# Rotary half swap of the q and k tiles: a stream shuffle on VectorE against a product with a permutation matrix on TensorE

### Which function is being tuned?

```python
def partial_rope(t, cos, sin):
    half = ROT_DIM // 2          # ROT_DIM = 16
    t1, t2, tp = t[..., :half], t[..., half:ROT_DIM], t[..., ROT_DIM:]
    return jnp.concatenate([t1 * cos - t2 * sin, t2 * cos + t1 * sin, tp], axis=-1)

h = rmsnorm(x, g_pre_mix[l])
z = h @ w_in[l]
qa, ka, va, qd, kd, vd, ga, gb = jnp.split(z, cuts, axis=-1)
qa = partial_rope(qa.reshape(B, S, 2 * DA_HEADS, DA_HEAD_DIM), cos, sin)
ka = partial_rope(ka.reshape(B, S, 2 * DA_HEADS, DA_HEAD_DIM), cos, sin)
...
qd = partial_rope(qd.reshape(B, S, DIL_HEADS, DIL_HEAD_DIM), cos, sin)
kd = partial_rope(kd.reshape(B, S, DIL_HEADS, DIL_HEAD_DIM), cos, sin)
```

### What does the change do?

The shuffle on VectorE is taken out. ScalarE copies each finished q/k tile from PSUM to `raw` in SBUF (two buffers), TensorE multiplies it by the 128x128 permutation matrix `swap` (already loaded in the kernel before) into bank 6 or 7, and VectorE's multiplications and addition follow as before. The swap of tile n is issued behind the matmuls of tile n+1 (those of tiles 0 and 1 behind tile 4, of 2 and 3 behind tile 5, of 4 and 5 behind tile 6); the last one stands alone behind tile 27's. ScalarE's copies stand ahead of its `hi_to` calls in the loop.

```diff
--- before.py
+++ after.py
@@ -122,7 +122,6 @@
 
 NORMS = ["g_pre_ffn1", "g_post_ffn1", "g_pre_mix", "g_post_mix", "g_pre_ffn2", "g_post_ffn2", "g_mix_2",
          "g_ffn_2", "g_final_2"]
-HALVES = [r + 8 if r < 8 else r - 8 if r < ROT else r for r in range(32)]
 TWO_PI = 2.0 * math.pi
 ROUND = 1.5 * 2.0 ** 23
 PI1 = 6.28125
@@ -334,7 +333,7 @@
         rope_arg, rope_sin = sem("rope_arg"), sem("rope_sin")
         silu_ready, act_ready = sem("silu_ready"), sem("act_ready")
         act_gated, act_hi = sem("act_gated"), sem("act_hi")
-        qk_ready = sem("qk_ready")
+        raw_copied, swapped, qk_ready = sem("raw_copied"), sem("swapped"), sem("qk_ready")
         v_copied, gate_copied = sem("v_copied"), sem("gate_copied")
         da_scores, da_nbias, da_exp, da_mixed = sem("da_scores"), sem("da_nbias"), sem("da_exp"), sem("da_mixed")
         da_turned, da_tcopied, da_out, ot_ready = sem("da_turned"), sem("da_tcopied"), sem("da_out"), sem("ot_ready")
@@ -690,6 +689,10 @@
 
 
             for n in range(28):
+                act_e.wait_ge(chunk_done, START["qk"] + n + 1)
+                if n >= 2:
+                    act_e.wait_ge(swapped, n - 1)
+                A(raw[:, n % 2, :], qk_bank(n)[:, 0:T], ACT.Copy).then_inc(raw_copied, 1)
                 hi_to(START["qk"] + n + 5)
                 between(n)
 
@@ -1135,9 +1138,8 @@
                     V.tensor_scalar(small[:, 176:192], pl, -RG_C, None, ALU.mult).then_inc(sp_ready, 1)
 
             for n in range(28):
-                dve.wait_ge(chunk_done, START["qk"] + n + 1)
+                dve.wait_ge(swapped, n + 1)
                 straight = qk_bank(n)[:, 0:T]
-                link(V.stream_shuffle(ps[:, 6 + n % 2, 0:T], straight, HALVES))
                 link(V.tensor_tensor(straight, straight, rope_c, ALU.mult))
                 link(V.tensor_tensor(rot[:, n % 2, :], ps[:, 6 + n % 2, 0:T], rope_s, ALU.mult))
                 V.tensor_tensor(qk[:, n, :], rot[:, n % 2, :], straight, ALU.add).then_inc(qk_ready, 1)
@@ -1765,6 +1767,14 @@
             ffn(0, START["ffn1"])
             spread_rstd(1)
 
+            def swap_tile(n):
+                pe.wait_ge(raw_copied, n + 1)
+                if n >= 2:
+                    pe.wait_ge(qk_ready, n - 1)
+                if n == 0:
+                    pe.wait_ge(r_kept, 2)
+                M(ps[:, 6 + n % 2, 0:T], swap, raw[:, n % 2, :], start=True, stop=True).then_inc(swapped, 1)
+
             def between(n):
 
                 if n == 8:
@@ -1802,8 +1812,10 @@
                     pe.wait_ge(qk_ready, n - 3 if n in (6, 7) or n > 9 else n - 7)
                 tile(START["qk"] + n, qk_bank(n)[:, 0:T], h_real).then_inc(chunk_done, 1)
                 for m in range(turned, min(turned + 2, n)):
+                    swap_tile(m)
                     between(m + 1)
                     turned = m + 1
+            swap_tile(27)
 
             pe.wait_ge(flt_k, 12)
             pe.wait_ge(qk_ready, 26)
```

### What did one profiled run look like?

How to read it: one execution, slowest core, us unless ns; L and a number is a source line. 1 busy time by engine, 2 the same in 40 slices (tenths; PEclk the granted TensorE clock), 3 DMA queues, 4 the chain that set the end, 5 groups by cost and what they waited for, 6 DMA issues and landing times.

```text
span 1907.3 us, 38388 instructions
## 1 busy us (share of the span) xinstructions
PE 1831.6 (96%) x14362; PEld 1758.0 (92%) x14362; DVE 1173.6 (62%) x2116; ACT 841.8 (44%) x1283; POOL 952.9 (50%) x385
## 2 busy tenths in 40 slices
PE   8999999999999999999999999899999999999998
PEld 7999997787989999987998999899999999999998
DVE  4666575574426565647662999899985555544344
ACT  4344532454454445568334455444433333333443
POOL 2566575742456666430004788400018888883442
PEclk8999999998999999899998999999999999999999
DMA  6555453521335555343454455434335555555553
GB/s 242 166 185 187 138 177 120 189 91 54 127 106 186 184 185 172 111 144 111 144 169 163 158 186 180 150 127 129 123 125 184 175 173 174 174 183 167 186 187 110
DMA packets 83906, 297.66 MB, mean 156 GB/s; under 512 B 10244, under 2 KB 12709, under 8 KB 83558
## 3 DMA queue, kind: packets, MB, share of 16 engines
q1 hardware_dynamic: 81376, 290.49, 46.2%
q10 hardware_dynamic: 2438, 5.89, 0.8%
HBM read 295.30 MB, written 1.05 MB: 155 GB/s over the span
## 4 chain that ended last, share of the span: by engine, by line
PE 78%; DVE 15%; issue 3%; POOL 2%; ACT 1%; DMA 0%; DVEq 0%; POOLq 0%; SPq 0%; ACTq 0%
PE ps L1625 21%; PE ps L1626 20%; PE ps L1627 20%; PE ps L2114 2%; PE ps L1822 2%; PE ps L1655 2%; POOL ring_lo L484 2%; DVE arena L1471 2%; DVE peer_split L1556 1%; PE ps L1674 1%; DVE ring_lo L1021 1%; PE ps L1675 1%; DVE arena L1423 1%; PE ps L1789 1%; PE ps L1996 1%
## 5 line engine op out<-in xcount | busy, mean ns | idle before, releaser
L1627 PE MATMUL ps<-h_hi,ring_lo 128*128 128x256 f32 (+1 forms) x2432 | 686.0, 282 | 0.0
L484 POOL TENSOR_TENSOR ring_lo<-ring,peer_split 128x1024 fp32r<-128x1024 f32 x176 | 439.8, 2499 | 377.3 <-ACT peer_split L593 371.9
L1627 PEld LDWEIGHTS ps<-h_hi,ring_lo 128*128 128x128 f32 x2432 | 465.0, 191 | 0.0
L484 POOL TENSOR_TENSOR ring_lo<-ring,main_hi 128x1024 fp32r<-128x1024 f32 x113 | 285.2, 2524 | 233.1 <-ACT main_hi L593 225.2
L484 POOL TENSOR_TENSOR ring_lo<-ring,more_hi 128x1024 fp32r<-128x1024 f32 x87 | 226.8, 2607 | 321.0 <-ACT more_hi L593 315.9
L593 ACT ACTIVATE peer_split<-ring 128x1024 fp32r<-128x1024 f32 x256 | 270.2, 1056 | 234.8 <-PE ps L1627 234.7
L1625 PE MATMUL ps<-peer_split 128*128 128x256 f32 x1024 | 290.7, 284 | 15.1 <-DVE peer_split L1556 12.6
L1625 PE MATMUL ps<-h_hi,peer_split 128*128 128x256 f32 x1024 | 292.8, 286 | 3.5 <-POOL ring_lo L484 2.0
L1626 PE MATMUL ps<-h_lo,peer_split 128*128 128x256 f32 x1024 | 289.0, 282 | 0.0
L1626 PE MATMUL ps<-peer_split 128*128 128x256 f32 x1024 | 288.7, 282 | 0.0
L1627 PE MATMUL ps<-peer_split,ring_lo 128*128 128x256 f32 x1024 | 287.4, 281 | 0.0
(11 more groups left out here) (352 smaller groups left out, 3810.2 us busy)
## 6 DMA issues: line engine op xcount, KB each, us to landing
ring<-in_stream SPq DMA_DIRECT2D x550, 512.0 KB, 3.3
arena<-in_decay ACTq DMA_DIRECT2D x1, 1536.0 KB
x<-in_x SPq DMA_DIRECT2D x4, 256.0 KB, 5.6
arena<-in_keys ACTq DMA_DIRECT2D x1, 1024.0 KB, 7.6
out<-h SPq DMA_DIRECT2D x4, 256.0 KB, 2.3
aux<-in_dft ACTq DMA_DIRECT2D x1, 816.0 KB
aux<-in_idft ACTq DMA_DIRECT2D x1, 768.0 KB
arena<-in_mask ACTq DMA_DIRECT2D x1, 768.0 KB, 6.9
```

The lines of the kernel that those rows point to most:

```text
L484: nc.gpsimd.tensor_tensor(ring_lo[:, c % NS, :], ring[:, c % NS, :], hi_part(c).bitcast(F32), ALU.subtract).then_inc(lo_pool, 1)
L1627: return M(out, w_lo, parts[0], start=False, stop=stop, skip_group_check=True)
```

### What were the times without the change?

| | |
|---|---|
| median of 3 runs | 1909.07 us (1908.35 to 1910.17) |
| the profiled execution | 1909.07 us, span 1907.3 us |
| mean granted TensorE clock | 0.975 of full speed |
| TensorE (PE) busy | 1831.6 us, 96% |
| VectorE (DVE) busy | 1173.6 us, 62% |
| ScalarE (ACT) busy | 841.8 us, 44% |
| GpSimd (POOL) busy | 952.9 us, 50% |
| the chain that ended last, by engine | PE 78%, DVE 15%, issue 3%, POOL 2%, ACT 1% |

### What was predicted before the run?

The prediction took TensorE to bound the kernel where the change acts. It summed 12.3 + 1.2 + 0.3 + 0.5 = 14.3 us of added time, forecasting 1923.4 us, slower by 0.75%, with a range of 1920.5 to 1927 us.

### Faster or slower?

Run time went up by 0.62%.

| | kernel before | changed kernel |
|---|---|---|
| executions of the first comparison, median | 1908.35 us (5: 1900.28 to 1910.17) | 1918.29 us (5: 1916.06 to 1921.98) |
| ratio, 95% interval | | 1.0062 (1.004 to 1.0086) |
| a second comparison, on another occasion, median | 1902.94 us (17: 1899.02 to 1908.2) | 1919.71 us (6: 1913.58 to 1923.85) |
| ratio, 95% interval | | 1.0085 (1.0065 to 1.0104) |
| profiled execution, span, granted clock | 1909.07 us, 1907.3 us, 0.975 | 1919.21 us, 1917.4 us, 0.975 |

The change makes the kernel slower.

The account below looks back on a forecast made before the run.

Parts of the forecast that it names:

- TensorE bounds this stage, so taking the shuffle off VectorE brings little: q/k projection: TensorE busy for all 10.00 us of each 10 us; removing 0.43 us shuffles for 28 tiles brings little back.
- Each product costs 0.438 us, 12.3 us in all: TensorE's q/k stream: 28 added plain f32 128x256 swap products, 0.438 us each, all on the path, 12.3 us.
- 1.2 us at tile 6: Early q/k projection: tile 6 waits for tile 2's bank, whose swap is issued only after tile 5; estimated 1.2 us.
- 0.3 us for the last copy: End of the q/k loop: the last swap waits for ScalarE's copy of the last tile, about 0.3 us.
- 0.5 us at the dilated values: Start of the dilated values: they wait for the last rotation, which begins a tile later less three shuffles; 0.5 us.
- the products slip into gaps, and VectorE's shorter work pays for them: q/k projection: hidden products and shorter VectorE waits nearly cancel 14.3 us; 1910.5 us, no change; chance 0.03 within 0.2%, 0.02 faster.

### Why the prediction had the main cost right and the time wrong

The main cause of the measured slowdown is stated first: 28 plain f32 products of 128x256 stand in a stream of TensorE that had no gap. The stage meant here runs from the first low product of the q/k projection's first four tiles to the first product of the value projections; it took 95.5 us before and 109.1 us after. With the 28 products left out, and the copies and the later rotations kept, it took 97.3 us: the products are 11.8 us of it, 0.42 us each. Of the other 1.8 us the rows show 1.5 us as waits of TensorE, 1.08 us early in the stage and 0.44 us at its end; some 0.3 us no row is put down to.

**"TensorE bounds this stage, so taking the shuffle off VectorE brings little": right.** TensorE was busy in all of every 10 us there before, and in all but 1.1 us of the stage after. VectorE's busy time fell from 1173.6 to 1154.4 us and nothing of that showed in the stage: adding 28 products to the kernel before, with the shuffle kept, made the stage 107.3 us long, and the changed kernel, without the shuffle, needs 1.8 us more than that.

**"Each product costs 0.438 us, 12.3 us in all": right, 4% high.** The row it was taken from is the busy time of another group of such products, in which each run also counts the drain of the pipeline behind it. In the chain of waits a product takes 0.43 us, and the stage grew by 0.42 us for each, 11.8 us in all. The Trainium skill, in "FP8 and Floating Point Precision", section "TensorE Precision Notes", says that true FP32 needs four passes through the array. Four passes of 256 columns, at one column for each cycle of 2.4 GHz, would be 0.427 us, an estimate; the trace agrees, with 0.43 us. A product in the rounded format stands 0.118 us behind the one before, 3.6 times less.

**"1.2 us at tile 6, 0.3 us for the last copy": right.** Tile 6 needs a bank whose swap is issued late, and TensorE waited 1.08 us there; the last product waited 0.44 us for ScalarE's copy. **"0.5 us at the dilated values" (the second value projection, which needs the last rotated tile): not there.** The value projections start and end 39.1 us apart in both kernels. The prediction set the later rotation against a TensorE that is "over a microsecond later" and left the 12 us of added products out of that lateness. TensorE came to the dilated values 14.4 us later than before, and VectorE's last rotation ended only 8.1 us later, so 6.4 us lay between them. Some of that distance is luck: VectorE's chain of small operations ahead of the last two rotations took 15.5 us in the first trace of the changed kernel and 22.1 us in the first of before, for a reason that was not traced. The wait did appear, 1.5 us long, when the products were left out, as TensorE then arrives earlier.

**The sum was 14.3 us, the stage grew by 13.6 us. The step that failed is the last one: adding that to one level of the kernel before (1909.07 us) and giving the end a range of 1920.5 to 1927 us, as if only the terms of the sum were uncertain.** No term was there for the granted clock. The changed kernel came out at 1918.29 us, below the range.

- The level of before was high, and this alone is enough for the miss. Its first three executions had a median of 1909.07 us, the profiled one at a mean granted clock of 0.975; 17 later ones have 1902.94 us and 7 more 1903.4 us, at a median clock of 0.977. 1902.94 + 13.6 = 1916.5 us, and even the predicted 14.3 us on that level would have given 1917.2 us, 1.1 us from the measured 1918.29 us. The changed kernel had no such shift: its two medians are 1918.29 and 1919.71 us. Why the first executions of before had less clock is open.
- The first pair of traces showed a smaller difference than the stage, for another reason. The changed kernel's lag shrank from 14.3 us at the end of the value projections to 9.9 us behind the dilated attention. TensorE's clock lay at 1.2 GHz for about 10 us there before, and for about 3 us after, which is worth about 3.4 us of the 4.4; the last 1.0 us is not traced. That does not come with the change each time: a second trace of the changed kernel had 10 us at half clock in the same place, kept its 14 us over a second trace of before, and a second comparison gave a ratio of 1.0085 instead of 1.0062. Behind the value projections, the eight traces of five kernels have between 1526.4 and 1535.1 us left, the kernel before 1530.8 to 1534.3 us and the changed one 1530.1 and 1534.0 us.

Most of the scatter of the changed kernel's executions is clock. Of 22 executions the fastest took 1910.52 us at a mean granted clock of 0.979 and the slowest 1926.62 us at 0.971; time times clock is 1870 us for both. Over all 22 the times have a standard deviation of 3.9 us, and time times clock one of 1.2 us. For the kernel before (24 later executions) it is 2.3 and 1.8 us, so less than half of its scatter is clock. The mean of time times clock is 1859.2 us for these 24 and 1872.1 us for 28 executions of the changed kernel: 12.9 us at full clock, an estimate of the change's cost over the whole kernel that a drop of the clock hardly moves, beside the stage's 13.6 us. The Trainium skill, in "TensorE: Matmul & The Clock Gate", Part 1, "What's actually happening", says that the window in which the monitor behind the clock gate watches the engine runs freely and is not reset when a kernel starts, so the point of the change of clock varies from run to run. That fits the two lengths of the drop in one program; no trace here shows the monitor itself.

**The strongest way to the other side, "the products slip into gaps, and VectorE's shorter work pays for them": refuted.** With each product issued twice the stage grew by another 11.3 us; about 0.9 us of the added 12 us filled the two waits, and no more than that was hidden. Why the dilated drop was short in some traces (one of the changed kernel, products left out, products doubled) and long in others, and whether the kernel before can have the short one, stays open: in its three traces it was always long.

### What carries over to other kernels?

Where the profile shows TensorE full, ask what a data movement put on it takes in its stream, here 0.42 us for a plain f32 128x256 product, and what waits it brings, here 1.5 us; freeing another engine paid nothing here. Read the price from the distance between records in the stream, not from a group's busy sum. Compare a changed stage from landmark to landmark (it repeated to 0.1 us here), and the end only over many executions of both kernels: in a single pair of traces 4.4 us of a lag of 14.3 us were gone behind a stretch with a shorter clock drop. When a time is forecast, let the range hold the scatter of the kernel before as well as the error of the sum.

### What did the runs show of the hardware?

TensorE stayed at half clock for 10 us in which it was busy throughout (in the stretch from 440 to 450 us of the kernel before, 10.00 us busy at a clock of 0.56), directly after a stretch of 10 us with 2.9 us of idle time. In the same place other executions had about 3 us, and one about 14 us. And a change of format between rounded and plain f32 products cost nothing measurable: 28 plain products took 11.8 us scattered one by one and 11.8 us in a block.
